# Delta scan: one product per head for guess and answer, answers kept by tokens, their norm and gate taken into the scan

## The chip, the cores and the metric

The program runs on one core of one Trainium2 chip. The metric is device time in microseconds (us) of one execution. A core has a matrix engine (TensorE, PE in the rows, its weight loads PEld), a vector engine (VectorE, DVE), a scalar engine (ScalarE, ACT), a general engine (GpSimd, POOL) and a queue that issues transfers (SyncE, SP). They run their own instruction lists and wait for one another on semaphores. A product of two float32 operands stands in the trace as two matrix instructions, a transpose as one.

## The reference

Three blocks follow one another on 512 tokens of width 1024. The change is in the second block, in its first branch, a gated delta rule with 4 heads of dimension 128, taken in chunks of 64 tokens:

```python
def step(S, xs):                       # one chunk of 64 tokens, all heads
    a_i, q_i, u_i, w_i, k_i, gl = xs
    v_new = u_i - jnp.einsum('bhck,bhkv->bhcv', w_i, S)
    o = jnp.einsum('bhck,bhkv->bhcv', q_i, S) + jnp.einsum('bhcs,bhsv->bhcv', a_i, v_new)
    S = S * gl[..., None, None] + jnp.einsum('bhck,bhcv->bhkv', k_i, v_new)
    return S, o
...
oA = gated_delta_rule(qA, kA, vA, gA, betaA)
yA = rms_norm(oA, gdn_norm).reshape(B, T, GDN_WIDTH).astype(dt) * jax.nn.silu(zA)
```

The eight steps depend on one another through the state `S` (128x128 a head). The answers `o` are normed over a head's 128 features, multiplied by a gain and by a gate. The result is one of the four branches that are merged by products with weights.

## The kernel before

The program is a row of stages, each a block with its own instruction lists and semaphores; a stage starts when all engines have left the one before. Activations lie with features on the partitions and the 512 tokens along the row. `delta_prepare` makes, for each tile of 128 tokens (two chunks), the operands of the scan: `u`, `wT` (w transposed, 64 columns a head and chunk), `q_dec` (decayed queries, features by tokens), `k_dec`, `a_qk` and `g_end`.

`delta_scan` (L2038 to L2104) then goes through the eight chunks `n` in a written order. On TensorE, for each of the 4 heads: the guess `w S` (L2059, stationary `wT` of 128 rows by 64 columns, moving state of 128 columns); the first half of the answer (L2066, stationary the state, 128 by 128, moving 64 columns of `q_dec`); the update of the state (L2071, stationary `k_dec` of 64 by 128, moving `fresh`, 128 columns); the second half of the answer (L2076, stationary `fresh`, 64 by 128, moving 64 columns of `a_qk`). TensorE takes its list in order. Between guess and update VectorE subtracts the guess from `u` (L2086, `fresh` is `v_new`), and after the update it makes the new state head by head (L2094); the next guess of a head waits for that head's state. ScalarE copies the finished answers out of PSUM (L2101), features on the partitions.

Two more stages end the branch. `delta_norm` is a call of the helper `chunk_norms` (L403): squares on ScalarE (L447) and VectorE (L479), sums over partitions by products with constants (L459), root (L449), reciprocal (L481), spreading by products (L469), scaling with the gain (L486). Its SP list also issues the load of the first unit of merge weights. `delta_gate` (`multiply`, L2150) multiplies the four heads into `y` (L2158). The stage `merge` (`gated_products`) begins with splitting its operands on ScalarE (L1532) and VectorE (L496, L500), and only then with products.

Of the kernel before, what the change touches and what calls it, by code (L numbers as in the profile page):

```python
# [16 lines left out]
P = 128  # L17
T = 512
# [1780 lines left out]
def delta_rule(k, qkv, g, beta, out):  # L1799
# [5 lines left out]
    with k.stage("delta_prepare") as (sb, sem):  # L1805
# [4 lines left out]
        wT = kept("w", [P, TT, W])  # L1810
        q_dec = kept("q_dec", [P, H, T])
# [3 lines left out]
        with ExitStack() as inner:  # L1815
# [29 lines left out]
            with nc.Block() as block:  # L1845
# [132 lines left out]
                def _(dve):  # L1978
                    def before(t, v):
# [20 lines left out]
                        v.then(dve.tensor_tensor(q_dec[:, :, here], qkv[:, 0:H, here], g_end[:, :, here], ALU.mult))  # L2000
# [17 lines left out]
                    for t in range(0, TT, 2):  # L2018
# [14 lines left out]
                        for p in range(2):  # L2033
                            dve.wait_ge(ps_[p], counts(t)[3] + 21)
                            v[p].then(dve.tensor_copy(u[:, t + p, :], k.bank(6)))
                            v[p].then(dve.tensor_copy(wT[:, t + p, 0:WC], k.bank(7, WC)))
                            v[p].then(dve.tensor_copy(wT[:, t + p, WC:2 * WC], k.bank(3 * p, WC)))
    with k.stage("delta_scan") as (sb, sem):  # L2038
        state = sb("state", [P, 2, H, P])
        fresh = sb("v_new", [P, 2, W])  # L2040
        cleared, guessed, corrected, answered, learned, kept_, taken = (sem(x) for x in (
            "state_cleared", "predictions_ready", "v_new_ready", "answers_ready", "updates_ready", "state_updated",
            "answers_taken"))
        N = T // C
        with nc.Block() as block:
            @block.gpsimd
# [4 lines left out]
            def _(pe):  # L2051
                pe.wait_ge(cleared, 1)
                for n in range(N):
                    t, rows = n // 2, slice((n % 2) * C, (n % 2 + 1) * C)
                    tok = slice(n * C, (n + 1) * C)
                    for h in range(H):
                        if n:
                            pe.wait_ge(kept_, H * (n - 1) + h + 1)
                        last = pe.matmul(k.psum[rows, (n % 2) * BANK + h * P:(n % 2) * BANK + (h + 1) * P],  # L2059
                                         wT[:, t, (n % 2 * H + h) * C:(n % 2 * H + h + 1) * C], state[:, n % 2, h, :], start=True, stop=True)  # L2060
                    last.then_inc(guessed, 1)
                    if n >= 2:
                        pe.wait_ge(taken, n - 1)
                    answer = k.psum[:, (2 + n % 2) * BANK:(2 + n % 2) * BANK + H * C].rearrange("p (h c) -> p h c", h=H)
                    for h in range(H):
                        pe.matmul(answer[:, h, :], state[:, n % 2, h, :], q_dec[:, h, tok], start=(h == 0), stop=False,  # L2066
                                  skip_group_check=True)
# [1335 lines left out]
```

## Time and profile before

| | |
|---|---|
| time, median of 3 runs | 3665.48 us (3661.77 to 3671.58) |
| profiled execution | 3665.46 us, of which 3663.6 us are the span from first to last instruction |
| TensorE busy | 3298.5 us, 90% of the span |
| VectorE, ScalarE, GpSimd busy | 2266.3, 1547.5, 267.0 us |
| `delta_scan`, first guess to last copy | 1437.54 to 1495.68 us |
| last copy to the first instruction of `merge` | 1495.68 to 1508.97 us |

Times are microseconds from the first instruction. Busy shares are averages over stages with different limits, so only the rows of a stage say what bounds it.

### The profile page before, as it was taken

How to read it: one execution, taken by the hardware profiler on the slowest of the kernel's cores; microseconds unless marked ns; L12 is line 12 of the kernel's file. 1: busy time of each engine (PE TensorE's matmuls, PEld its weight loads, DVE VectorE, ACT ScalarE, POOL GpSimd, SP SyncE). 2: the span in 40 equal slices, each digit the busy share in tenths (PEclk: the TensorE clock that was granted, in tenths of full speed). 3: DMA queues.
4: the chain of work that ended last, by engine and by line, in shares of the span. 5: the costliest groups of instructions: out<-in, count | busy, mean ns of one | idle time of the engine just before them, and what ended most of it. 6: DMA issues, size and time to landing. Idle time of an engine off the chain costs nothing. (4 is left out here: it accounts for less than half of the span.)

```text
span 3663.6 us, 48102 instructions
## 1 busy us (share of the span) xinstructions
PE 3298.5 (90%) x17242; PEld 2543.2 (69%) x17242; DVE 2266.3 (62%) x2919; ACT 1547.5 (42%) x1932; POOL 267.0 (7%) x195
## 2 busy tenths in 40 slices
PE   7887999999978878899987977869999999999996
PEld 5655787875437567788755745758888888888885
DVE  4375665336613364455455384458888888888885
ACT  1263332010022631110123143247777777777774
POOL 0000000000000000000000000001212222222211
PEclk9889999999989887799988988969999999999998
DMA  5411222231112000122254201059999999999994
GB/s 162 154 30 44 83 93 87 96 109 74 69 36 81 1 2 2 52 95 95 93 236 171 81 1 44 25 229 409 394 379 376 376 377 375 378 374 380 371 383 170
DMA packets 170826, 639.67 MB, mean 175 GB/s; under 512 B 13241, under 2 KB 89145, under 8 KB 113874
## 3 DMA queue, kind: packets, MB, share of 16 engines
q1 hardware_dynamic: 160434, 599.53, 43.1%
q0 software_dynamic: 9648, 35.13, 3.6%
q10 hardware_dynamic: 624, 3.35, 0.2%
q8 instruction: 82, 1.34, 0.2%
q14 instruction: 38, 0.31, 0.0%
HBM read 610.12 MB, written 30.46 MB: 175 GB/s over the span
## 5 line engine op out<-in xcount | busy, mean ns | idle before, releaser
L500 DVE TENSOR_TENSOR experts_rest<-experts_weights,experts_leading 128x2048 fp32r<-128x2048 f32 x386 | 879.2, 2285 | 87.2 <-ACT experts_leading L3074 85.7
L3074 ACT CAST experts_leading<-experts_weights 128x2048 fp32r<-128x2048 f32 x387 | 728.6, 1904 | 31.1 <-PEq L3064 16.6
L506 PE MATMUL psum<-experts_leading,experts_xT_leading 128*128 128x512 f32 x1024 | 403.4, 394 | 7.9 <-DVE experts_rest L500 7.9
L507 PE MATMUL psum<-experts_rest,experts_xT_leading 128*128 128x512 f32 x1024 | 405.3, 396 | 0.0
L508 PE MATMUL psum<-experts_leading,experts_xT_rest 128*128 128x512 f32 x1024 | 403.7, 394 | 0.0
L506 PEld LDWEIGHTS psum<-experts_leading,experts_xT_leading 128*128 128x128 f32 x1024 | 193.2, 189 | 53.0 <-DVE experts_rest L500 8.3
L507 PEld LDWEIGHTS psum<-experts_rest,experts_xT_leading 128*128 128x128 f32 x1024 | 193.5, 189 | 44.8
L508 PEld LDWEIGHTS psum<-experts_leading,experts_xT_rest 128*128 128x128 f32 x1024 | 193.3, 189 | 43.5
L506 PE MATMUL psum<-experts_leading,experts_hidden_leading 128*128 128x512 f32 x512 | 211.4, 413 | 3.1 <-DVE experts_hidden_rest L3160 3.1
L507 PE MATMUL psum<-experts_rest,experts_hidden_leading 128*128 128x512 f32 x512 | 201.4, 393 | 0.0
L508 PE MATMUL psum<-experts_leading,experts_hidden_rest 128*128 128x512 f32 x512 | 200.7, 392 | 0.0
L506 PE MATMUL psum<-ff_up_source_leading,ff_up_leading 128*128 128x512 f32 x352 | 140.6, 399 | 10.0 <-DVE ff_up_source_rest L500 10.0
L508 PE MATMUL psum<-ff_up_source_leading,ff_up_rest 128*128 128x512 f32 x352 | 139.0, 395 | 0.0
L507 PE MATMUL psum<-ff_up_source_rest,ff_up_leading 128*128 128x512 f32 x352 | 138.3, 393 | 0.0
L2983 POOL DMA_INDIRECT expert_sums<-experts_y,experts_targets x32 | 76.2, 2382 | 730.0 <-ACT experts_y L3096 730.0
L506 PEld LDWEIGHTS psum<-experts_leading,experts_hidden_leading 128*128 128x128 f32 x512 | 96.1, 188 | 32.7 <-DVE experts_rest L500 16.1
L508 PEld LDWEIGHTS psum<-experts_leading,experts_hidden_rest 128*128 128x128 f32 x512 | 96.1, 188 | 21.8
L506 PE MATMUL psum<-erge_gate_source_leading,merge_leading 128*128 128x512 f32 x256 | 100.9, 394 | 10.2 <-DVE merge_gate_source_rest L500 7.5
L1537 ACT ACTIVATE merge_gate<-psum,parameters 128x512 f32<-128x512 f32 x32 | 22.1, 690 | 207.4 <-PE psum L508 207.4
L507 PEld LDWEIGHTS psum<-experts_rest,experts_hidden_leading 128*128 128x128 f32 x512 | 96.6, 189 | 16.2
L3085 ACT ACTIVATE experts_silu<-psum 128x256 f32<-128x256 f32 x128 | 49.4, 386 | 132.0 <-DVE experts_lin L3147 131.8
L507 PE MATMUL psum<-merge_gate_source_rest,merge_leading 128*128 128x512 f32 x256 | 100.6, 393 | 0.0
(761 smaller groups left out, 6871.7 us busy)
## 6 DMA issues: line engine op xcount, KB each, us to landing
experts_weights<-in_w_up SPq DMA_DIRECT2D x259, 1024.0 KB, 9.6
experts_weights<-in_w_down SPq DMA_DIRECT2D x128, 1024.0 KB, 6.4
ada_unit<-in_w_ada SPq DMA_DIRECT2D x12, 2048.0 KB, 18.5
merge_first<-in_w_merge SPq DMA_DIRECT2D x16, 768.0 KB, 4.4
merge_weights<-in_w_merge SPq DMA_DIRECT2D x16, 768.0 KB, 4.1
ff_up_first<-in_w_up SPq DMA_DIRECT2D x11, 1024.0 KB, 4.8
ff_up_weights<-in_w_up SPq DMA_DIRECT2D x11, 1024.0 KB, 4.8
down_first<-in_w_down SPq DMA_DIRECT2D x8, 704.0 KB, 4.7
```

Of the source, the lines that this page charges most:

```text
L500: return dve.tensor_tensor(out, src, leading.bitcast(F32), ALU.subtract)
L506: pe.matmul(out, lh, rh, start=start, stop=False)
L507: pe.matmul(out, lh, rl, start=False, stop=False)
L508: return pe.matmul(out, ll, rh, start=False, stop=stop)
L1537: act.activation(gate[:, s, :], k.bank(2 * s), ACT.Sigmoid, bias=col(bias, n + q * N)).then_inc(opened[s], 1)
L2983: pool.indirect_dma_start(out=sums, out_offset=bass.IndirectOffsetOnAxis(ap=targets[:, s:s + 1], axis=0), in_=y[:, :, :].rearrange("p u n ...
L3074: act.copy(leading[h % LEADING], weights.half(h)).then_inc(masked, 1)
L3085: act.activation(silu[:, u % 2, :], unit_bank(u)[:, 0:HALF], ACT.Silu, scale=SWIGLU_ALPHA).then_inc(silued, 1)
```

## The change

`wT` and `q_dec` become one tensor `wq` with 256 columns for each tile and head: 64 columns of w of the tile's first chunk, 128 of decayed queries, 64 of w of its second chunk. One product per head with 128 neighbouring columns as stationary operand gives the guess in one half of the partitions of a PSUM bank and the first half of the answer in the other. The second half of the answer has `a_qk` (64 by 64) as stationary operand and `fresh` as moving one, and adds into the same bank. So answers come by tokens: 64 tokens on partitions, 4 heads x 128 features along the row.

The stages `delta_norm` and `delta_gate` are gone. ScalarE copies a chunk's answers, and after a tile's second chunk squares and sums each head along the row and takes the root; VectorE takes the reciprocal and scales (`scale`); TensorE turns the tile back by four transposes (`turn`); VectorE multiplies gain and gate into `y` (`gate`, two instructions). For the first three tiles this stands in the lists one tile later, between the instructions of the scan; for the last one it stands behind them. The load of the first merge weights is issued from the scan's block.

```diff
-def delta_rule(k, qkv, g, beta, out):
+def delta_rule(k, qkv, g, beta, answers, y, then):
...
-        wT = kept("w", [P, TT, W])
-        q_dec = kept("q_dec", [P, H, T])
+        wq = kept("w_q", [P, TT, H, 4 * C])
...
-                        v.then(dve.tensor_tensor(q_dec[:, :, here], qkv[:, 0:H, here], g_end[:, :, here], ALU.mult))
+                        v.then(dve.tensor_tensor(wq[:, t, :, C:3 * C], qkv[:, 0:H, here], g_end[:, :, here], ALU.mult))
...
                             v[p].then(dve.tensor_copy(u[:, t + p, :], k.bank(6)))
-                            v[p].then(dve.tensor_copy(wT[:, t + p, 0:WC], k.bank(7, WC)))
-                            v[p].then(dve.tensor_copy(wT[:, t + p, WC:2 * WC], k.bank(3 * p, WC)))
+                            v[p].then(dve.tensor_copy(wq[:, t + p, :, 0:C], heads(k.bank(7, WC))))
+                            v[p].then(dve.tensor_copy(wq[:, t + p, :, 3 * C:4 * C], heads(k.bank(3 * p, WC))))
...
-        cleared, guessed, corrected, answered, learned, kept_, taken = (sem(x) for x in (
-            "state_cleared", "predictions_ready", "v_new_ready", "answers_ready", "updates_ready", "state_updated",
-            "answers_taken"))
+        junk, sums, std, rstd = sb("junk", [P, H, P]), *(sb(x, [P, TT, H]) for x in ("sums", "std", "rstd"))
+        cleared, guessed, corrected, answered, learned, kept_, taken, squared, rooted, inverted, scaled, turned, gated = (
+            sem(x) for x in ("state_cleared", "guesses_ready", "v_new_ready", "answers_ready", "updates_ready", "state_updated",
+                             "answers_taken", "squares_summed", "roots_ready", "inverses_ready", "answers_scaled",
+                             "answers_turned", "branch_gated"))
         N = T // C
...
         with nc.Block() as block:
+            @block.sync
+            def _(sp):
+                then(sp, sem)
+
...
             @block.tensor
             def _(pe):
+                def turn(t):
+                    pe.wait_ge(scaled, t + 1)
+                    if t >= 2:
+                        pe.wait_ge(gated, 2 * (t - 1))
+                    for h in range(H):
+                        hs = slice(h * P, (h + 1) * P)
+                        last = pe.transpose(k.bank(6 + t % 2)[:, hs], answers[:, t, hs], k.c("ident"))
+                    last.then_inc(turned, 1)
+
                 pe.wait_ge(cleared, 1)
                 for n in range(N):
-                    t, rows = n // 2, slice((n % 2) * C, (n % 2 + 1) * C)
-                    tok = slice(n * C, (n + 1) * C)
+                    t, rows, others = n // 2, halves[n % 2], halves[1 - n % 2]
+                    bank = k.bank(n % 2)
+                    if n >= 2:
+                        pe.wait_ge(taken, n - 1)
                     for h in range(H):
                         if n:
                             pe.wait_ge(kept_, H * (n - 1) + h + 1)
-                        last = pe.matmul(k.psum[rows, (n % 2) * BANK + h * P:(n % 2) * BANK + (h + 1) * P],
-                                         wT[:, t, (n % 2 * H + h) * C:(n % 2 * H + h + 1) * C], state[:, n % 2, h, :], start=True, stop=True)
+                        last = pe.matmul(bank[:, h * P:(h + 1) * P], wq[:, t, h, n % 2 * P:(n % 2 + 1) * P], state[:, n % 2, h, :],
+                                         start=(h == 0), stop=False, skip_group_check=True)
                     last.then_inc(guessed, 1)
-                    if n >= 2:
-                        pe.wait_ge(taken, n - 1)
-                    answer = k.psum[:, (2 + n % 2) * BANK:(2 + n % 2) * BANK + H * C].rearrange("p (h c) -> p h c", h=H)
-                    for h in range(H):
-                        pe.matmul(answer[:, h, :], state[:, n % 2, h, :], q_dec[:, h, tok], start=(h == 0), stop=False,
-                                  skip_group_check=True)
+                    if n % 2 and n >= 3:
+                        turn(t - 1)
                     pe.wait_ge(corrected, n + 1)
...
                         hs = slice(h * P, (h + 1) * P)
-                        last = pe.matmul(answer[:, h, :], fresh[rows, n % 2, hs],
-                                         a_qk[rows, t, h * C:(h + 1) * C], start=False, stop=(h == H - 1),
-                                         skip_group_check=True)
+                        last = pe.matmul(bank[others, hs], a_qk[rows, t, h * C:(h + 1) * C], fresh[rows, n % 2, hs],
+                                         start=False, stop=(h == H - 1), skip_group_check=True)
                     last.then_inc(answered, 1)
+                turn(TT - 1)
...
             @block.vector
             def _(dve):
+                def scale(t):
+                    dve.wait_ge(rooted, t + 1)
+                    dve.reciprocal(rstd[:, t, :], std[:, t, :]).then_inc(inverted, 1)
+                    dve.wait_ge(inverted, t + 1)
+                    a = answers[:, t, :].rearrange("p (h v) -> p h v", h=H)
+                    dve.tensor_tensor(a, a, rstd[:, t, :].unsqueeze(2).broadcast_to([P, H, P]), ALU.mult).then_inc(scaled, 1)
+
+                def gate(t):
+                    dve.wait_ge(turned, t + 1)
+                    ps = k.bank(6 + t % 2).rearrange("p (h c) -> p h c", h=H)
+                    for n, rows in enumerate(halves[::-1]):
+                        here = y[:, 0:H, t * P + n * C:t * P + (n + 1) * C]
+                        dve.scalar_tensor_tensor(here, ps[:, :, rows], k.p("gdn_norm"), here, ALU.mult, ALU.mult).then_inc(gated, 1)
+
                 for n in range(N):
-                    t, rows = n // 2, slice((n % 2) * C, (n % 2 + 1) * C)
+                    t, rows = n // 2, halves[n % 2]
                     dve.wait_ge(guessed, n + 1)
-                    dve.tensor_tensor(fresh[rows, n % 2, :], u[rows, t, :], k.psum[rows, (n % 2) * BANK:(n % 2 + 1) * BANK],
+                    dve.tensor_tensor(fresh[rows, n % 2, :], u[rows, t, :], k.bank(n % 2)[rows, :],
                                       ALU.subtract).then_inc(corrected, 1)
                     dve.wait_ge(learned, n + 1)
                     if n:
@@ -2093,14 +2120,26 @@
                         end = (n + 1) * C - 1
                         dve.scalar_tensor_tensor(state[:, 1 - n % 2, h, :], state[:, n % 2, h, :], g_end[:, h, end:end + 1],
                                                  k.bank(4 + n % 2)[:, h * P:(h + 1) * P], ALU.mult, ALU.add).then_inc(kept_, 1)
+                    if n % 2 == 0 and n:
+                        scale(t - 1)
+                    elif n >= 3:
+                        gate(t - 1)
+                scale(TT - 1)
+                gate(TT - 1)
...
             @block.scalar
             def _(act):
                 for n in range(N):
+                    t, others = n // 2, halves[1 - n % 2]
                     act.wait_ge(answered, n + 1)
-                    act.copy(out[:, :, n * C:(n + 1) * C],
-                             k.psum[:, (2 + n % 2) * BANK:(2 + n % 2) * BANK + H * C].rearrange("p (h c) -> p h c", h=H)
-                             ).then_inc(taken, 1)
+                    act.copy(answers[others, t, :], k.bank(n % 2)[others, :]).then_inc(taken, 1)
+                    if n % 2:
+                        act.wait_ge(taken, n + 1)
+                        for h in range(H):
+                            act.activation(junk[:, h, :], answers[:, t, h * P:(h + 1) * P], ACT.Square,
+                                           accum_out=sums[:, t, h:h + 1]).then_inc(squared, 1)
+                        act.wait_ge(squared, H * (t + 1))
+                        act.activation(std[:, t, :], sums[:, t, :], ACT.Sqrt, bias=k.c("eps_2"), scale=1.0 / P).then_inc(rooted, 1)
...
             with ExitStack() as k.gdn:
-                answers = k.h[:, 0:GDN_HEADS, :]
-                delta_rule(k, short, g, beta, answers)
-            w_gate = FirstUnit(k, "merge", lambda slot: [(slot[:, :], k.dram["w_merge"][0, :, :])], (KD + 4) * P)
-            chunk_norms(k, "delta_norm", [(answers[:, n, :], answers[:, n, :], k.p("gdn_norm")) for n in range(GDN_HEADS)],
-                        1, 1.0 / P, "eps_2", then=w_gate.load)
-            multiply(k, "delta_gate", [(y[:, n, :], y[:, n, :], answers[:, n, :]) for n in range(GDN_HEADS)])
+                w_gate = FirstUnit(k, "merge", lambda slot: [(slot[:, :], k.dram["w_merge"][0, :, :])], (KD + 4) * P)
+                delta_rule(k, short, g, beta, k.h, y, w_gate.load)
```

TensorE's list, two neighbouring chunks of the scan. Before:

```order
L2059 MATMUL psum<-delta_scan_state,delta_w 64x128 x4
L2066 MATMUL psum<-delta_q_dec,delta_scan_state 128x64 x4
L2071 MATMUL psum<-delta_scan_v_new,delta_k_dec 128x128 x4
L2076 MATMUL psum<-delta_a_qk,delta_scan_v_new 128x64 x4
L2059 MATMUL psum<-delta_scan_state,delta_w 64x128 x4
L2066 MATMUL psum<-delta_q_dec,delta_scan_state 128x64 x4
L2071 MATMUL psum<-delta_scan_v_new,delta_k_dec 128x128 x4
L2076 MATMUL psum<-delta_a_qk,delta_scan_v_new 128x64 x4
```

After, chunks 2 and 3 (L2076 is guess with first half of the answer, L2084 the update, L2089 the second half of the answer, L2064 the turn of the tile before):

```order
L2076 MATMUL psum<-delta_scan_state,delta_w_q 128x128 x4
L2084 MATMUL psum<-delta_scan_v_new,delta_k_dec 128x128 x4
L2089 MATMUL psum<-delta_scan_v_new,delta_a_qk 64x128 x4
L2076 MATMUL psum<-delta_scan_state,delta_w_q 128x128 x4
L2064 MATMUL psum<-constants,normed 128x128 x4
L2084 MATMUL psum<-delta_scan_v_new,delta_k_dec 128x128 x4
L2089 MATMUL psum<-delta_scan_v_new,delta_a_qk 64x128 x4
```

Of four groups a chunk three are left, and four transposes stand between guess and update in chunks 3, 5 and 7.

ScalarE's list from the last copy of the scan to the first instruction of `merge` (L1532). Before:

```order
L2101 COPY normed<-psum 128x4x64 x8
L2045 UNCONDITIONAL_BRANCH
L440 UNCONDITIONAL_BRANCH
L442 ACT_TABLE_LOAD
L442 ACTIVATE delta_norm_warm<-constants 128x1
L447 ACTIVATE delta_norm_sq<-normed 128x512 x2
L449 ACTIVATE delta_norm_std<-psum,constants 128x128
L426 UNCONDITIONAL_BRANCH
L1528 UNCONDITIONAL_BRANCH
L1532 ACTIVATE merge_gate_source_leading<-residual 128x512 x8
```

After, from the copies of the last tile:

```order
L2135 COPY normed<-psum 64x512 x2
L2139 ACTIVATE delta_scan_junk,delta_scan_sums<-normed 128x128 x4
L2142 ACTIVATE delta_scan_std<-delta_scan_sums,constants 128x4
L2047 UNCONDITIONAL_BRANCH
L1528 UNCONDITIONAL_BRANCH
L1532 ACTIVATE merge_gate_source_leading<-residual 128x512 x8
```

The loading of the root's table has left this end of the list; it stands once, behind the squares of the first tile.

VectorE's list from the last updates of the state (L2094) to `merge` (L496). Before:

```order
L2094 SCALAR_TENSOR_TENSOR delta_scan_state<-delta_scan_state,delta_g_end,psum 128x128 x4
L2045 UNCONDITIONAL_BRANCH
L473 UNCONDITIONAL_BRANCH
L479 TENSOR_TENSOR delta_norm_sq<-normed 128x512 x2
L481 RECIPROCAL delta_norm_rstd<-delta_norm_std 128x128
L486 SCALAR_TENSOR_TENSOR normed<-normed,parameters,psum 128x512 x4
L426 UNCONDITIONAL_BRANCH
L2155 UNCONDITIONAL_BRANCH
L2158 TENSOR_TENSOR second_branches<-second_branches,normed 128x512 x4
```

After, chunk 7 and what follows it:

```order
L2113 TENSOR_TENSOR delta_scan_v_new<-delta_u,psum 64x512
L2121 SCALAR_TENSOR_TENSOR delta_scan_state<-delta_scan_state,delta_g_end,psum 128x128 x4
L2108 SCALAR_TENSOR_TENSOR second_branches<-psum,parameters,second_branches 128x4x64 x2
L2098 RECIPROCAL delta_scan_rstd<-delta_scan_std 128x4
L2101 TENSOR_TENSOR normed<-normed,delta_scan_rstd 128x512
L2108 SCALAR_TENSOR_TENSOR second_branches<-psum,parameters,second_branches 128x4x64 x2
L2047 UNCONDITIONAL_BRANCH
```

Only the last tile's reciprocal, scaling and gating stay behind the scan; the wide instructions over 512 tokens are gone.

## Rows read from the trace of the kernel before

**Rows 1.** The page: its first line.

```profile
span 3663.6 us, 48102 instructions
```

**Rows 2.** Stretches: length; busy time (instructions) of PE, PEld, DVE, ACT, POOL; PEclk; DMA.

```profile
1437.50:1440.20 2.70, 2.66 (x17) 2.37 (x17) 0.68 (x1) 0.00 (x0) 0.00 (x0) 0.76 0.00 0
...
1458.60:1496.00 37.40, 37.05 (x161) 34.14 (x160) 9.04 (x25) 2.18 (x6) 0.00 (x0) 0.50 0.00 1
```

**Rows 3.** Timeline of one chunk: start, duration, engine, line, count [idle before, releaser].

```profile
1443.78 1.97 PE L2059 MATMUL psum<-delta_scan_state,delta_w 128*64 128x128 f32 x8
...
1445.67 1.97 PE L2066 MATMUL psum<-delta_q_dec,delta_scan_state 128*128 128x64 f32 x8
1445.78 0.69 DVE L2086 TENSOR_TENSOR delta_scan_v_new<-delta_u,psum 64x512 f32<-64x512 f32 x1 [2.37 <-PE psum L2059]
...
1447.57 2.07 PE L2071 MATMUL psum<-delta_scan_v_new,delta_k_dec 64*128 64x128 f32 x8
...
1449.44 1.80 PE L2076 MATMUL psum<-delta_a_qk,delta_scan_v_new 64*128 64x64 f32 x8
1449.69 1.12 DVE L2094 SCALAR_TENSOR_TENSOR delta_scan_state<-delta_scan_state,delta_g_end,psum 128x128 f32<-128x128 f32 x4 [3.21 <-PE psum L2071]
...
1451.18 1.97 PE L2059 MATMUL psum<-delta_scan_state,delta_w 128*64 128x128 f32 x8
```

**Rows 4.** Timeline of the first chunk: its guess and its subtraction.

```profile
1437.54 1.09 PE L2059 MATMUL psum<-delta_scan_state,delta_w 128*64 128x128 f32 x8 [2.45 <-POOL delta_scan_state L2048]
...
1438.67 0.68 DVE L2086 TENSOR_TENSOR delta_scan_v_new<-delta_u,psum 64x512 f32<-64x512 f32 x1 [2.18 <-PE psum L2059]
```

**Rows 5.** Timeline from the scan's last answers to the start of `merge`.

```profile
1493.84 1.80 PE L2076 MATMUL psum<-delta_a_qk,delta_scan_v_new 64*128 64x64 f32 x8
...
1495.68 0.37 ACT L2101 COPY normed<-psum 128x256 f32<-128x256 f32 x1 [7.03 <-PE psum L2076]
...
1500.80 0.95 DVE L481 RECIPROCAL delta_norm_rstd<-delta_norm_std 128x128 f32<-128x128 f32 x1 [2.73 <-ACT delta_norm_std L449]
1501.87 0.97 PEld L469 LDWEIGHTS psum<-delta_norm_rstd,delta_norm_column 32*128 32x128 f32 x16 [1.99 <-issue]
...
1506.17 2.50 DVE L2158 TENSOR_TENSOR second_branches<-second_branches,normed 128x512 f32<-128x512 f32 x4 [0.32 <-PEq L426]
...
1508.97 4.27 ACT L1532 ACTIVATE erge_gate_source_leading<-residual 128x512 fp32r<-128x512 f32 x8 [8.20 <-PEq L2154]
```

**Rows 6.** Timeline of `delta_prepare`: transposes, products, ScalarE and VectorE reading PSUM.

```profile
1384.31 1.08 PE L1867 MATMUL psum<-constants,second_qkv 128*128 128x128 f32 x4 [1.65 <-DVE delta_w L2037]
...
1388.94 2.07 PE L1881 MATMUL psum<-constants,delta_gb 128*128 128x128 f32 x8
...
1391.05 0.60 ACT L1964 ACTIVATE delta_g_end<-psum 128x512 f32<-128x512 f32 x1 [1.61 <-PE psum L1881]
1426.13 0.42 DVE L2030 TENSOR_TENSOR delta_inverse<-delta_inverse,psum 128x256 f32<-128x256 f32 x1 [0.51 <-PE psum L1918]
```

**Rows 7.** Timelines of two other stages: sums along a row, a root, a reciprocal.

```profile
150.08 1.28 ACT L1162 ACT_TABLE_LOAD   x1
...
151.37 0.30 ACT L1162 ACTIVATE mixed_root<-mixed_mean,constants 128x4 f32<-128x4 f32 x1
...
151.70 0.18 DVE L1216 RECIPROCAL mixed_rstd<-mixed_root 128x4 f32<-128x4 f32 x1 [3.19 <-ACT mixed_root L1162]
...
1273.66 0.40 ACT L998 ACTIVATE fox_probs<-fox_masked,fox_top 128x128 f32<-128x128 f32 x1 [4.92 <-DVE fox_top L946]
1273.96 0.19 ACT L998 ACTIVATION_READ_ACCUMULATOR fox_probs<-fox_masked,fox_top 128x1 f32 x1
1274.06 0.39 ACT L998 ACTIVATE fox_probs<-fox_masked,fox_top 128x128 f32<-128x128 f32 x1
```

**Rows 8.** Stretches of `delta_prepare` around a change of the granted clock.

```profile
1384.30:1391.00 6.70, 6.69 (x40) 5.71 (x41) 0.85 (x3) 0.94 (x3) 0.00 (x0) 0.50 0.00 0
1391.20:1394.00 2.80, 2.29 (x44) 2.15 (x40) 1.29 (x3) 1.41 (x3) 0.00 (x0) 1.00 0.00 0
```

## The prediction

> **What bounds the kernel now.** I read the page first: of a span of 3663.6 us [rows 1] the change touches some 71 us, so what it is worth must be read there alone. The table of stretches comes next. In the scan TensorE is busy 37.05 of 37.40 us while VectorE is busy 9.04 and ScalarE 2.18 [rows 2]; and the granted clock, 0.76 as a mean over the scan's first 2.70 us, is 0.50 in that long stretch [rows 2]. That is the lower of its two levels, 1.2 of 2.4 GHz. The reader is to see that TensorE sets the scan's pace, and that it does so at half clock.
>
> The timeline of one chunk says how. From guess to guess pass 7.40 us (1443.78 to 1451.18), cut into 1.89 (guess), 1.90 (first half of the answer), 1.87 (update) and 1.74 (second half) [rows 3]. TensorE never waits for VectorE: the subtraction ends at 1446.47, while TensorE runs its second group until 1447.57; the state updates begin at 1449.69 and are done at 1450.81, before the next guess at 1451.18 [rows 3]. The two groups of the answer move 64 columns and take as long as the others, which move 128: what they cost is eight instructions with their weight loads, not columns.
>
> Last, the timeline behind the scan: the last product ends at 1495.64, ScalarE starts its copy at 1495.68, and the first instruction of `merge` starts at 1508.97 [rows 5]. These 13.33 us are a chain through three engines, with two stage changes.
>
> **The change, part by part.**
>
> *A chunk.* One group goes, but it was the work behind which the subtraction hid, so what counts is the new chain. I step it from guess to guess at the low clock.
> - Guess with first half of the answer: 128 stationary, 128 moving columns. The nearest row has just these shapes, L1881: start 1388.94, its reader on ScalarE starts 1391.05, so 2.11 us [rows 6], at clock 0.50 [rows 8]. The old guess took 2.00 by the same measure (1443.78 to 1445.78) [rows 3]; I take 2.11.
> - Subtraction 0.69 [rows 3], same shape as before.
> - From VectorE to TensorE: L481 ends at 1501.75, weights load at 1501.87, 0.12 [rows 5]. The quickest hand-over shown between engines is 0.04 (last product to copy) [rows 5]; I take 0.12.
> - Update 1.87 to the start of the next group [rows 3], unchanged.
> - Second half of the answer, now 64x64 stationary and 128 moving: 1.74 by its old row, 1.87 by the update's row, which moves as many columns [rows 3]. Its weights are narrower than in either, so I take 1.74.
>
> Sum 6.53 us, against 7.40: 0.87 less. The state is no bound: updates begin 2.12 after the update group [rows 3], that is 5.04 after the guess, and the first head's is ready some 0.3 later, before TensorE is done at 6.53. Seven chunks give 6.1 us. The first chunk starts on a high clock: 1.13 to its subtraction and 0.68 for it [rows 4], then 0.12, 1.87 and 1.74, together 5.54 against the 6.24 between 1437.54 and 1443.78 [rows 3, 4]: 0.7 us.
>
> *The turns.* Four transposes stand three times between guess and update. Four such took 1.08 us (L1867) [rows 6] at clock 0.50 [rows 8]. I take TensorE as free 2.00 after the guess's start, when the old guess was done [rows 3]; it would else wait until 2.92, and the turn ends at 3.08, so 0.16 each, 0.5 in all. If nothing hid them it would be 3.2.
>
> *Beside the scan.* ScalarE, after a tile's second chunk: copy 0.60 by L1964 [rows 6], four squares at 0.40 from start to start and 0.19 for the last sum, table 1.28 (once), root 0.30 [rows 7]; with hand-overs 4.4 us. VectorE takes the root only after the next chunk's state updates, at 5.04 + 1.12 = 6.16 of that chunk, so the root is there. Then reciprocal 0.18 [rows 7] and the scaling of 512 columns, 0.69 by the subtraction's row, with hand-overs until 7.2; the turn asks at 6.53 + 2.00 = 8.5, the next subtraction at 8.6. The two gates (0.42 each by L2030 [rows 6]) fill the same hole of the odd chunks. All this costs nothing while those 1.3 us of room stand; what lies beyond them would be added once for each of three tiles.
>
> *In `delta_prepare`* the copies and the query product write other addresses, as many elements in runs of 64 or 128: nothing. *The load of the first merge weights* is issued on SP at the scan's start instead of behind it; the scan's list on SP holds nothing else, and nobody waits for the load before `merge`. No gain either: before, `merge` began without waiting for it.
>
> *Behind the scan.* In place of 13.33 us: hand-over 0.04, copy 0.60, squares 1.60 + 0.19, root 0.30, reciprocal 0.18, scaling 0.69, turn 1.08, gates 0.84, six hand-overs at 0.10, and 0.30 from block to block (`delta_gate` ends at 1508.67, `merge` starts 1508.97 [rows 5]): 6.4 us. So 6.9 less. With hand-overs of 0.04 it would be 6.1, with 0.2 it would be 7.0.
>
> *Sum.* 6.1 + 0.7 - 0.5 + 6.9 = 13.2 us. The profiled execution took 3665.46 us, 1.9 over its span, practically the median of the runs (3665.48). The forecast is 3665.5 - 13.2 = **3652.3 us**, with a range of its own of 3648 to 3656: the bounds above make some 2 us each way, and the runs shown lie up to 6 us from their median.
>
> **The clock.** Would it stay low in the scan? Before, it stayed at 0.50 through a stretch in which TensorE stood busy 37.05 of 37.40 us [rows 2], with groups that use half of the array's rows or columns or move few columns. In `delta_prepare` it rose from 0.50 to 1.00 behind 6.7 us of busy time that held full 128x128 products [rows 8]. The new guess is a full product, and in chunks 3, 5 and 7 full transposes follow it; but each chunk then has two half-used groups and, but for the turn, a pause. I take the low clock, as in the row of the scan itself.
>
> The Trainium skill (TensorE: Matmul & The Clock Gate, Part 1) says that sustained TensorE activity releases the throttled clock. The trace of this scan, busy 99% at clock 0.50, does not agree with that as it stands; by the rule the old scan would already have run fast, and the new one with its pauses would have less claim to. Its Part 4 adds that transposes do not count as busy, which no row here isolates; by that the turns would not raise the clock, and the sum stays 13.2.
>
> **Rivals.**
>
> *A: the clock rises within the scan.* The same eight instructions took 1.13 at the high clock against 2.00 [rows 3, 4], a factor of 0.57. The three groups of a chunk (2.11, 1.87, 1.74) would be 3.23 instead of 5.72: 2.5 us less per chunk. For one to three chunks that gives 3650 to 3645 us, for seven 3635. For it: the full products of [rows 8]. Against it: the row of the scan [rows 2], and that the chain at high clock leaves TensorE idle 0.8 of 4.0 us a chunk.
>
> *B: the new chain is slower than its rows.* If the second half of the answer costs what the guess does (2.11, 0.37 more in 8 chunks, 3.0), the turns hide not at all (2.7 more) and the tail takes 7.0 (0.6 more), 3658.6 us: within 0.3% of before.
>
> *C: the turn waits for the norm, and the kernel is slower.* Place: TensorE's wait for the scaled answers in chunks 3, 5, 7, with the update and every later guess queued behind it. It decides once the root comes so late that each turn waits 4.4 us, for 3 x 4.4 eats the 13.2; past 8.1 us each the time is over 3676.5. The root would have to come some 12 us behind the tile's answers, where the rows give 4.4; the room named above speaks against it.
>
> **How the numbers follow.** The forecast gets 0.55, A 0.30, B 0.12, C 0.03. A measurement of this kernel can tell about 0.3%, 11 us, from no change: faster means below 3654.5, slower above 3676.5. Of the forecast's 0.55 some 0.48 lies below 3654.5; with A's 0.30 and 0.02 of B that is 0.80 faster; the rest of the forecast and of B makes 0.17 the same; C 0.03 slower. The range 3643 to 3657 takes in A up to three chunks and half of B; below it lies a clock high for most of the scan (0.05), above it the rest of B and C (0.10).
>
> **What would show it.** In the new profile: guess to guess 6.5 us in even chunks and up to 0.2 more in chunks 3, 5, 7; TensorE waiting some 0.8 us for the subtraction in each chunk without a turn; scan from first guess to last product 51.8 instead of 58.1 us; 6.4 us from there to `merge`; clock 0.50. Stretches of 1.00 in the scan and chunks of 4 us would be A; a second half of the answer above 1.9 us or a gap in front of the turns longer than 0.2 would be B or C. I would be wrong above all if the clock behaves otherwise than in the old scan.

## The result

| | before | after |
|---|---|---|
| median (lowest to highest, runs) | 3664.18 us (3661.77 to 3671.58, 4) | 3641.40 us (3639.08 to 3643.55, 4) |
| ratio | | 0.9934, 95% interval 0.9918 to 0.9950 |
| profiled run | 3665.46 us | 3639.08 us |
| first guess to last product of the scan | 58.11 us | 41.66 us |
| last product to `merge` | 13.32 us | 5.57 us |

The kernel is 22.8 us faster; the forecast was 3652.3, and its range began at 3643. The page's first line, against [rows 1]:

```profile
span 3637.2 us, 47895 instructions
```

The span is 26.4 us shorter, of which 24.2 lie between the first guess and `merge`: 16.4 in the scan, 7.8 behind it. The rest, 2 us, lies behind that stretch and was not traced further.

The table of stretches, against [rows 2], with the same columns:

```profile
1438.70:1459.10 20.40, 18.32 (x75) 16.07 (x76) 6.36 (x18) 4.60 (x13) 0.00 (x0) 0.50 0.06 25
1459.20:1465.90 6.70, 5.87 (x44) 4.89 (x43) 4.01 (x13) 2.36 (x11) 0.00 (x0) 1.00 0.01 2
1466.00:1469.30 3.30, 3.30 (x16) 2.97 (x16) 1.31 (x2) 0.28 (x1) 0.00 (x0) 0.50 0.01 2
1469.40:1479.00 9.60, 8.59 (x64) 7.09 (x63) 6.20 (x18) 2.74 (x12) 0.00 (x0) 1.00 0.00 0
```

The last but two of the numbers is the granted clock. Before, it was 0.50 through the scan but for the first 1.4 us; now it is 1.00 (2.4 GHz) in two stretches, 16.3 us together. Guess to guess took 5.82, 6.75, 6.74, 4.96, 4.03, 5.23, 4.03 us. The timeline shows a chunk at the low clock (chunk 1), against [rows 3], then chunk 3, in which the clock rises, and last the pause of chunk 4 and the guess of chunk 5, in which it falls:

```profile
1443.12 2.07 PE L2076 MATMUL psum<-delta_scan_state,delta_w_q 128*128 128x128 f32 x8
...
1445.23 0.69 DVE L2113 TENSOR_TENSOR delta_scan_v_new<-delta_u,psum 64x512 f32<-64x512 f32 x1 [2.77 <-PE psum L2076]
1445.97 1.78 PEld L2084 LDWEIGHTS psum<-delta_scan_v_new,delta_k_dec 64*128 64x128 f32 x8 [1.08 <-DVE delta_scan_v_new L2113]
...
1447.97 1.56 PEld L2089 LDWEIGHTS psum<-delta_scan_v_new,delta_a_qk 64*64 64x64 f32 x8 [0.22 <-issue]
...
1449.87 1.78 PEld L2076 LDWEIGHTS psum<-delta_scan_state,delta_w_q 128*128 128x128 f32 x8 [0.33 <-issue]
...
1456.61 2.07 PE L2076 MATMUL psum<-delta_scan_state,delta_w_q 128*128 128x128 f32 x8
...
1458.47 0.93 PE L2064 MATMUL psum<-constants,normed 128*128 128x128 f32 x4
1458.72 0.69 DVE L2113 TENSOR_TENSOR delta_scan_v_new<-delta_u,psum 64x512 f32<-64x512 f32 x1 [1.96 <-PE psum L2076]
...
1459.46 1.16 PE L2084 MATMUL psum<-delta_scan_v_new,delta_k_dec 64*128 64x128 f32 x8
1460.55 0.84 PEld L2089 LDWEIGHTS psum<-delta_scan_v_new,delta_a_qk 64*64 64x64 f32 x8
...
1461.56 0.97 PEld L2076 LDWEIGHTS psum<-delta_scan_state,delta_w_q 128*128 128x128 f32 x8 [0.17 <-issue]
...
1463.49 1.16 PE L2084 MATMUL psum<-delta_scan_v_new,delta_k_dec 64*128 64x128 f32 x8 [0.77 <-DVE delta_scan_v_new L2113]
...
1465.59 1.76 PE L2076 MATMUL psum<-delta_scan_state,delta_w_q 128*128 128x128 f32 x8
```

The chunk at the low clock goes by the forecast's steps: 2.11, 0.69, 0.05 to the update, 2.00, 1.90. In chunk 3 the first turn stands right behind the guess (1458.47), and the update after it takes 1.09 to the next group instead of 2.00, the answers 1.01 instead of 1.90.

The timeline behind the scan, against [rows 5]:

```profile
1478.99 0.58 ACT L2135 COPY normed<-psum 64x512 f32<-64x512 f32 x1 [3.46 <-PE psum L2089]
...
1479.61 0.31 ACT L2139 ACTIVATE delta_scan_junk<-normed 128x128 f32<-128x128 f32 x1
1479.82 0.19 ACT L2139 ACTIVATION_READ_ACCUMULATOR delta_scan_junk<-normed 128x1 f32 x1
1479.91 0.29 ACT L2139 ACTIVATE delta_scan_junk<-normed 128x128 f32<-128x128 f32 x1
...
1480.91 0.30 ACT L2142 ACTIVATE delta_scan_std<-delta_scan_sums,constants 128x4 f32<-128x4 f32 x1
1481.24 0.18 DVE L2098 RECIPROCAL delta_scan_rstd<-delta_scan_std 128x4 f32<-128x4 f32 x1 [1.35 <-ACT delta_scan_std L2142]
1481.46 0.69 DVE L2101 TENSOR_TENSOR normed<-normed,delta_scan_rstd 128x512 f32<-128x512 f32 x1
...
1482.20 1.11 PE L2064 MATMUL psum<-constants,normed 128*128 128x128 f32 x4 [3.25 <-DVE normed L2101]
1483.36 0.88 DVE L2108 SCALAR_TENSOR_TENSOR second_branches<-psum,parameters,second_branches 128x256 f32<-128x256 f32 x2 [1.21 <-PE psum L2064]
...
1484.53 1.15 ACT L1532 ACTIVATE erge_gate_source_leading<-residual 128x512 fp32r<-128x512 f32 x2 [3.32 <-PEq L2047]
```

It is the chain that was stepped, in the same order. Squares follow each other at 0.30, not 0.40, and the six hand-overs take 0.03 to 0.05 and not 0.10.

### The profile page after: what moved, and what is told of

Read it like the earlier page. It is cut to its first block and busy times, and to the rows that moved or that the text cites. A ratio compares the mean times of both kernels' runs of the same rounds, so it can differ in the third digit from the quotient of the medians.

```text
span 3637.2 us, 47895 instructions
## 1 busy us (share of the span) xinstructions
PE 3270.4 (90%) x17130; PEld 2517.9 (69%) x17130; DVE 2265.1 (62%) x2924; ACT 1553.7 (43%) x1964; POOL 271.4 (7%) x194
## 5 line engine op out<-in xcount | busy, mean ns | idle before, releaser
L500 DVE TENSOR_TENSOR experts_rest<-experts_weights,experts_leading 128x2048 fp32r<-128x2048 f32 x386 | 879.2, 2285 | 87.6 <-ACT experts_leading L3109 86.2
L506 PEld LDWEIGHTS psum<-experts_leading,experts_hidden_leading 128*128 128x128 f32 x512 | 96.1, 188 | 33.0 <-DVE experts_rest L500 16.3
```

The costliest lines, as they stand in the source:

```text
L500: return dve.tensor_tensor(out, src, leading.bitcast(F32), ALU.subtract)
L506: pe.matmul(out, lh, rh, start=start, stop=False)
```

## The experiments

The theory after the result: what the kernel won over the forecast is the granted clock, and what raised it are the turns, four transposes of 128x128 right behind a guess of the same size. The rivals: that TensorE merely has fewer or shorter pauses; that the new form of the products does it without the turns; that turns kept inside the scan save their time on other engines. The eight kernels ran in two sets of four, each set on one chip beside the kernel before: 3664.69 us (3660.67 to 3668.09, 15 runs) in the first, 3663.03 us (3658.24 to 3667.42, 15 runs) in the second. "Scan" is first guess to last product in the profiled run, "tail" from there to `merge`.

| | scan | tail | median us | ratio, 95% interval |
|---|---|---|---|---|
| before | 58.11 | 13.32 | | |
| the change | 41.66 | 5.57 | 3641.40 | 0.9934, 0.9918 to 0.9950 |
| turns behind the scan | 53.13 | 7.30 | 3651.22 | 0.9965, 0.9951 to 0.9979 |
| ... with blank turns in their place | 41.67 | 6.38 | 3644.95 | 0.9945, 0.9932 to 0.9959 |
| ... with small products in each pause | 54.47 | 7.30 | 3657.98 | 0.9983, 0.9974 to 0.9992 |
| ... with blank turns behind the update | 56.27 | 6.84 | 3658.04 | 0.9986, 0.9977 to 0.9995 |
| old scan with blank turns | 42.95 | 13.21 | 3650.26 | 0.9956, 0.9943 to 0.9970 |
| the change, blank turns in every other chunk | 35.06 | 5.12 | 3634.40 | 0.9925, 0.9911 to 0.9938 |
| ... and in the pauses ahead of the scan | 32.35 | 5.58 | 3634.83 | 0.9921, 0.9908 to 0.9935 |
| ... and behind it, into `merge` | 32.35 | 5.12 | 3634.08 | 0.9917, 0.9903 to 0.9930 |

A blank turn is four transposes of a constant into a bank of PSUM that nobody reads. Against before, the medians moved by up to 5.3 us less than scan and tail of the profiled runs, with turns behind the scan by 2.5 more. What lies outside the stretch, much the same program in all ten kernels but for the blank transposes of the last two, took 3589.9 to 3597.3 us in the profiled runs (span less scan and tail). So a few us between two medians say nothing; the theories are judged by scan and clock, as one profiled run of each kernel shows them, and the medians say that the sign and most of the size reach the kernel's time.

**Turns behind the scan.**

```diff
-                    if n % 2 and n >= 3:
-                        turn(t - 1)
...
-                turn(TT - 1)
+                for t in range(TT):
+                    turn(t)
```

The gates follow on VectorE. Expected: 

> The change, with the turns and gates of the first three tiles taken out of the scan and put behind it; root, reciprocal and scaling stay where they are, so all of the computation is done. Theory 1 (the four transposes right behind the full 128x128 guess raised TensorE's clock within the scan): the granted clock stays at 0.50 from about 2 us into the scan to its end, a chunk takes 6.7 us throughout, the scan from first guess to last product 53 us instead of 41.7, the rest behind it 6 us; time 3651 to 3655 us. Theory 2 (the full 128x128 guess alone raises it): the clock rises in the scan as it does with the turns, scan 40 to 46 us, 3640 to 3647 us. Theory 3 (the clock is beside the point, the chain is what got shorter): the chunks that ran at 4.0 us stay at 4.0 us.

Measured: all chunks but the first 6.75, and the stretch table of this kernel shows the low clock throughout:

```profile
1442.00:1493.80 51.80, 45.72 (x185) 39.22 (x185) 16.70 (x46) 10.07 (x35) 0.00 (x0) 0.50 0.03 11
```

The first theory held: the new form without turns in it stays at 0.50, so the full guess alone does not raise the clock. The tail is longer than expected, 7.30 for 6. The median, 3651.22 us, is 13.5 under its kernel before, where the forecast had 13.2; that agreement is luck, for scan and tail of the profiled run are only 11.0 shorter, and the other 2.5 lie in the rest of the program.

**Blank turns in their place.** As the run before, and

```diff
+                    if n % 2 and n >= 3:
+                        for h in range(H):
+                            pe.transpose(k.bank(2)[:, h * P:(h + 1) * P], k.c("ident"), k.c("ident"))
```

Expected: 

> As the kernel with the turns behind the scan, but in chunks 3, 5 and 7 four transposes of a constant stand where the turns stood; nobody reads their result. Theory 1: the clock rises in or right behind chunk 3 and again after falls, chunks at the high clock take 4.0 us, scan 38 to 47 us, time 3639 to 3647 us. Theories 2 and 3: no different from the kernel with the turns behind the scan.

Measured: chunks of 5.82, 6.75, 6.74, 4.96, 4.03, 5.23, 4.03, the pattern of the change to 0.01 us. Two of its stretches, and its timeline of TensorE in chunk 3:

```profile
1437.80:1458.10 20.30, 18.34 (x76) 16.09 (x76) 6.27 (x18) 4.60 (x13) 0.00 (x0) 0.50 0.06 24
1458.20:1464.90 6.70, 5.88 (x45) 4.91 (x43) 3.20 (x11) 2.37 (x11) 0.00 (x0) 1.00 0.01 2
```

```profile
1455.59 2.07 PE L2076 MATMUL psum<-delta_scan_state,delta_w_q 128*128 128x128 f32 x8
1457.46 0.94 PE L2081 MATMUL psum<-constants 128*128 128x128 f32 x4
1458.45 1.16 PE L2085 MATMUL psum<-delta_scan_v_new,delta_k_dec 64*128 64x128 f32 x8
1459.53 1.08 PE L2090 MATMUL psum<-delta_scan_v_new,delta_a_qk 64*64 64x128 f32 x8
```

The first theory held: transposes whose result is thrown away make the scan 11.5 us shorter. The medians of the two kernels are 6.3 us apart and their intervals overlap, so the cause rests on the traces. That the turns are done in the scan is worth 0.8 us of tail (6.38 to 5.57); that something of their kind stands there is worth the clock.

**Small products in each pause.** As turns behind the scan, and behind each guess

```diff
+                    for h in range(2):
+                        pe.matmul(k.bank(2)[others, h * P:(h + 1) * P], k.c("ident")[rows, 0:C], k.c("ident")[rows, :],
+                                  start=True, stop=True)
```

Expected: 

> As the kernel with the turns behind the scan, but in every chunk two extra products of 64x64 by 128 columns of constants (a quarter of the array, four matrix instructions, about the time of four transposes) stand between guess and update; nobody reads their result. Theory 1 (what counts is full-array work): the clock stays at 0.50, chunks 6.7 to 7.0 us, scan 53 to 55 us, 3652 to 3656 us. Theory 4 (what counts is that the pause is closed, as the Trainium skill's rule of sustained activity reads): the clock rises in the first chunks and stays, scan 34 to 42 us, 3634 to 3642 us.

Measured: 6.94 a chunk, and 3657.98 us, 2 above what the first theory expected. The stretch table, with TensorE busy without a gap and the clock low:

```profile
1443.00:1490.00 47.00, 47.00 (x192) 39.55 (x191) 15.00 (x41) 9.49 (x34) 0.00 (x0) 0.50 0.00 1
```

So it is not enough that TensorE is never idle: with the pause filled by these products the clock is no higher than with the pause. This goes with [rows 2], and the first rival falls as a cause by itself; that the pause has to be closed as well is not excluded.

**Blank turns behind the update**, in chunks 3, 5 and 7, with the pause left between guess and update:

```diff
                     last.then_inc(learned, 1)
+                    if n % 2 and n >= 3:
+                        for f in range(H):
+                            pe.transpose(k.bank(2)[:, f % H * P:(f % H + 1) * P], k.c("ident"), k.c("ident"))
```

Expected: 

> The change with all turns behind the scan, and in chunks 3, 5 and 7 four blank transposes between the update and the second half of the answer, not right behind the guess as in the run with blank turns. Theory 1 (full transposes raise the clock wherever they stand in the chunk): high stretches as there, scan 42 to 45 us, 3645 to 3648. Theory 2 (they have to follow the full guess without a pause): clock 0.50, three chunks longer by 0.9, scan 53.1 + 2.7 = 55.8, 3654.

Measured: 7.80 in chunks 3 and 5, 0.50 through the scan. The first theory fell; the scan came out as by the second (56.27 for 55.8), the time 4 us above it. The stretch, and the timeline of chunk 3:

```profile
1440.00:1494.00 54.00, 48.56 (x196) 41.33 (x196) 16.12 (x45) 10.09 (x35) 0.00 (x0) 0.50 0.01 5
```

```profile
1457.38 2.07 PE L2076 MATMUL psum<-delta_scan_state,delta_w_q 128*128 128x128 f32 x8
1460.24 2.08 PE L2082 MATMUL psum<-delta_scan_v_new,delta_k_dec 64*128 64x128 f32 x8 [0.78 <-DVE delta_scan_v_new L2115]
1462.24 1.11 PE L2087 MATMUL psum<-constants 128*128 128x128 f32 x4
1463.29 1.97 PE L2090 MATMUL psum<-delta_scan_v_new,delta_a_qk 64*64 64x128 f32 x8
```

The same twelve transposes cost 3.1 us of scan here (56.27 against 53.13) and save 11.5 where they follow the guess. Between this run and the one with blank turns in place of the turns, both the neighbours of the transposes and the pause behind the guess differ, and these were not told apart; the next run bears on the neighbours.

**The old scan with blank turns.** The kernel before, and behind its guess (L2059), in all eight chunks:

```diff
+                    for f in range(H):
+                        pe.transpose(k.bank(6)[:, f % H * P:(f % H + 1) * P], k.c("ident"), k.c("ident"))
```

Expected: 

> The kernel before, and in each of the eight chunks of its old scan four transposes of a constant behind the guess, whose results nobody reads. Theory 1 (four full transposes a chunk raise the clock whatever the form of the scan, so most of what the change won over its forecast is the clock and not the new form): the granted clock rises to 1.00 in the first chunks; a chunk then takes 7.40 x 0.57 + 0.66 = 4.9 us, the first two 7 to 8.3, the scan some 45 us instead of 58.1, and the time is 11 to 14 us under before, 3651 to 3655, although there is more work. Theory 2 (it needs the new guess, a product that fills the array, right in front of the transposes; the old scan's three half-used groups keep the clock low): 0.50 throughout, each chunk 0.9 longer, scan 65 us, 3672.

Measured: guess to guess 6.88, 8.15, 6.01, then 4.37 four times, where 4.9 was expected. Stretches, and TensorE's timeline around the rise in the third chunk:

```profile
1439.70:1456.50 16.80, 16.80 (x77) 15.67 (x76) 3.81 (x11) 0.74 (x2) 0.00 (x0) 0.50 0.00 0
1457.00:1480.00 23.00, 23.00 (x191) 21.40 (x191) 9.05 (x25) 1.86 (x5) 0.00 (x0) 1.00 0.01 2
```

```profile
1453.12 1.97 PE L2059 MATMUL psum<-delta_scan_state,delta_w 128*64 128x128 f32 x8
1455.01 1.12 PE L2063 MATMUL psum<-constants 128*128 128x128 f32 x4
1455.92 1.34 PE L2068 MATMUL psum<-delta_q_dec,delta_scan_state 128*128 128x64 f32 x8
1457.20 1.16 PE L2073 MATMUL psum<-delta_scan_v_new,delta_k_dec 64*128 64x128 f32 x8
```

The first theory held: 32 useless transposes take 15.2 us off the old scan and 12.8 off the kernel. The old scan with them (42.95) is nearly as short as that of the change (41.66): in the scan the change won 11.5 us by its clock, and by its own form 5.0 at the low clock (58.11 to 53.13). The guess in front of these transposes has a stationary operand of 64 columns, so a guess that fills the array is not needed. TensorE has no pause here (16.80 busy of 16.80); that the pause is what kept the clock low in the run before is likely by this, but not shown, for there were twelve transposes there and 32 here.

**Blank turns in every other chunk.** The change, and

```diff
                     if n % 2 and n >= 3:
                         turn(t - 1)
+                    else:
+                        for h in range(H):
+                            pe.transpose(k.bank(2)[:, h * P:(h + 1) * P], k.c("ident"), k.c("ident"))
```

Expected: 

> The change, with four transposes of a constant also in the chunks that have no turn (0, 1, 2, 4 and 6), between guess and update; nobody reads their result. Theory 1: the clock rises within the first two chunks and stays up longer, since in each chunk full-array work follows full-array work; scan 33 to 39 us, time 3632 to 3639 us. If transposes cost more at the high clock than the pause of 0.8 us hides (four took 0.66 there), up to 0.3 us a chunk is lost. Theory 3: only the cost remains, 0 to 2 us slower than the change.

Measured: 5.82, 4.96, then 4.03 or 4.04 to the end. Stretches:

```profile
1440.10:1446.60 6.50, 6.22 (x27) 5.61 (x27) 1.56 (x6) 0.58 (x1) 0.00 (x0) 0.50 0.17 70
1447.00:1473.00 26.00, 24.27 (x182) 20.55 (x182) 15.29 (x43) 9.49 (x34) 0.00 (x0) 1.00 0.00 1
```

With transposes in chunk 4 too, the clock does not fall in chunk 5, as it did in the change. Scan and tail are 7.0 us shorter than in the change, the median 7.0. The two intervals of the ratio overlap, so the kernel's gain over the change rests on the traces.

**Busy into the scan, and through `merge`.** In addition nine and eight transposes around the last products of `delta_prepare` and four ahead of the first guess; in the second kernel also twelve behind the last answers, six behind the last turn and twenty ahead of `merge`'s first products.

Expected of the first: 

> The changed kernel with blank transposes in the five chunks without a turn, as before, and beside that blank transposes in the pauses of TensorE ahead of the scan: nine and eight around the last products of the preparation, four in front of the first guess. Theory 1 (the clock fell at the scan's start because TensorE had stood idle 2.45 us in front of it, and pauses filled with full transposes keep it up): 1.00 from the first guess on; all chunks 4.0, the scan 8 x 4.0 = 32.5 us instead of 35.1, the start of the scan not later; 3631 to 3633. Theory 2 (it falls there for what TensorE did earlier in the preparation, products of 64x64): it still falls some 1.3 us behind the first guess, chunks as without the filling, 35.1, 3634.

Expected of the second: 

> As the run that is busy into the scan, and beside that blank transposes behind it: twelve between the last answers and the last turn, six behind that turn, twenty in front of the first products of merge. Theory 1: the clock stays at 1.00 through the tail into merge, whose first 5 us of products run in some 2.9: 2 to 3 us less than that run. Theory 2 (merge's start is bound by the splitting of its operands on VectorE, or the blank transposes come in the way of the last turn): no gain, or 1 us more.

Measured: in the first, all chunks 4.03 or 4.04, and the clock high from the start:

```profile
1437.90:1470.00 32.10, 29.80 (x223) 25.36 (x224) 17.96 (x49) 10.07 (x35) 0.00 (x0) 1.00 0.07 25
```

So the fall 1.2 to 1.5 us behind the first guess, in every kernel without these transposes, comes from what stands ahead of the scan: pauses, the last of 2.45 us ([rows 4]), without such products in them. Whether it is the length of the pauses or the lack of products was not told apart. The first theory held for clock and scan: the scan takes 32.35 us, 32.5 expected and 2.7 less than in the run before; scan and tail together take 2.25 less. The median, 3634.83 against 3634.40, does not show it, nor could it: the runs of each of these three kernels lie 6 to 11 us apart.

In the second kernel the second theory held. The clock stays high in `merge`'s first products too, and they follow each other at 0.23 us instead of 0.43. But the next group of products waits for VectorE's split of weights (L500), the first row below, and starts 16.46 us behind `merge`'s first instruction; so it does without the filling, in the run with blank turns in every other chunk, the second row. What TensorE gains it waits away, and by then the clock has fallen, as the stretches of the second kernel show:

```profile
1495.28 0.79 PE L506 MATMUL psum<-erge_gate_source_leading,merge_leading 128*128 128x512 f32 x1 [3.36 <-DVE merge_rest L500]
```

```profile
1495.15 0.50 PE L506 MATMUL psum<-erge_gate_source_leading,merge_leading 128*128 128x512 f32 x1 [1.92 <-DVE merge_rest L500]
```

```profile
1473.00:1495.00 22.00, 14.61 (x85) 11.59 (x83) 19.46 (x34) 10.51 (x24) 0.00 (x0) 0.98 0.19 67
1494.00:1500.70 6.70, 5.42 (x13) 4.26 (x14) 4.55 (x4) 0.00 (x0) 0.00 (x0) 0.50 0.19 78
```

## Why the prediction was wrong

The step that failed is the clock: "I take the low clock, as in the row of the scan itself." The row was one of other work. It showed 0.50 for the groups of the old scan, busy 37.05 of 37.40 us; the prediction had [rows 8] beside it, where the clock rose behind full 128x128 products, and put a full guess and full transposes back to back in three chunks, but gave rival A 0.30. The runs showed that the transposes behind the guess decide: without them the new scan stays at 0.50 and takes 53.13 us, with twelve of them behind the guesses of chunks 3, 5 and 7 the clock rises and it takes 41.67.

- *Rival A* came true. Its price per chunk, 2.5 us, was measured as 2.7 (6.75 to 4.03), its chunk of 4.0 as 4.03. Its count was too small: at the high clock ran part of chunk 3, chunk 4, part of 5, and 6 and 7, together 11.5 us (53.13 to 41.66), which is 4.2 whole chunks at 2.7 and not one to three. With the forecast's 13.2 it makes 24.7, against the 24.2 measured between first guess and `merge`.
- *Its argument against*, that TensorE would stand idle 0.8 us of 4.0, did not hold as it stands: chunks 4 and 6 of the change have that pause and ran at 1.00 throughout. But the clock fell 0.4 us into chunk 5, behind a chunk with the pause and without transposes, and rose again behind the turn of chunk 5; with transposes in the pause of chunk 4 too it did not fall (blank turns in every other chunk).
- *The chunk at the low clock*: 6.75, forecast 6.53. Guess 2.11 and subtraction 0.69 as forecast; hand-over 0.05 for 0.12; update 2.00 for 1.87; second half of the answer 1.90 for 1.74. Behind these two groups TensorE's weight loads stand idle 0.22 and 0.33 us, put down to issue, before the next group starts. Over the scan this is 1.8 us too little, first chunk (5.82 for 5.54) included.
- *The turns* cost nothing in their place, forecast 0.5: in chunk 3 the subtraction ends at 1459.41 and the update starts at 1459.46, and in chunks 5 and 7 it is 0.06 as well. Rival C has nothing for it: in chunk 3 the turn starts right behind the guess, and its scaled answers were there from 1456.76 (1456.07 and 0.69 of L2101).
- *Rival B* is in the sizes only: the answers did come out above the old row (1.90 for 1.74), but the turns were hidden and the tail was shorter.
- *The tail*: 5.57, forecast 6.4. Squares took 0.5 less, hand-overs the rest; the table load (1.28 at 1451.88, chunk 2) is hidden, as forecast.
- *The sum at the low clock* comes near because its errors cancel. The scan at that clock is 5.0 shorter (58.11 to 53.13) and the change's tail 7.8, which makes 12.7, an estimate from two kernels, for the 13.2 forecast: the steps of the scan were 1.8 too short, the turns 0.5 too dear, the tail 0.8 too long.

The Trainium skill (TensorE: Matmul & The Clock Gate, Part 1) says that sustained activity releases the throttled clock. As the profile counts busy time, the runs do not agree: busy 47.00 of 47.00 us at 0.50 with small products, and 24.27 of 26.00 at 1.00 with blank turns. Its Part 4 says that transposes do not count as busy in the same way; if so they could not raise the clock, and the run with blank turns in their place does not agree, since twelve transposes there are the only difference to a scan at 0.50 throughout.

## What to carry to other kernels

Where TensorE sets the pace, read the granted clock of that stage first and price a change at both levels; a rival that moves the clock can be worth more than all the steps that were counted. A row at the low clock holds for the work that it shows: when the change puts products of another size side by side, or takes a pause away between them, the row no longer answers for the clock. The quickest test is a few transposes of a constant, whose result nobody reads: the old scan had no pause for them, and at the low clock they made a chunk longer (8.15 for 7.40), but they raised the clock and took 12.8 us off a kernel that had otherwise been left as it was. It counts where they stand: behind the update they only cost time.

## What the runs showed of the hardware

- TensorE was busy 47.00 of 47.00 us at a granted clock of 0.50 with products of 64x64 and 64x128 between full ones, and stayed there.
- Four transposes of 128x128 right behind each guess of 128x128, blank or turns, raised the clock within two chunks and kept it up to the scan's end. In three chunks alone they raised it in the first of the three when they stood behind the guess (scan 41.67 us), and not at all behind the update (56.27).
- Four blank ones behind each guess with 64 stationary columns, in the old scan, raised it in the third chunk.
- Pauses of 0.20 to 0.34 us in each chunk at 1.00 (24.27 busy of 26.00) did not lower it. Behind the pauses ahead of the scan, the last of 2.45 us, it fell, and it did not where transposes stood in them.
- A group of eight instructions with 128 moving columns takes 2.11 us (to its reader's start), 2.00 or 1.90 (to the next group's start) at the low clock with a stationary operand of 128x128, 64x128 or 64x64, and 1.20, 1.09 and 1.01 at the high one.
- The second group of `merge`'s products starts 16.46 us behind the stage's first instruction, whether the products before it begin at 0.43 us from start to start or run at 0.23 throughout; its wait ends with VectorE's split.
- Squares with a sum along a row of 128 follow one another at 0.30 us, the read of the sum included.
